# A rotation's swapped halves written by the eviction instead of by DMA, with stores and loads moved around it

**Trace summary.** How to read it: one execution, slowest core, us unless ns; L and a number is a source line. 1 busy time by engine, 2 the same in 40 slices (tenths; PEclk the granted TensorE clock), 3 DMA queues, 4 the chain that set the end, 5 groups by cost and what they waited for, 6 DMA issues and landing times.

```text
span 3372.1 us, 50212 instructions
## 1 busy us (share of the span) xinstructions
PE 3230.6 (96%) x19286; PEld 2905.1 (86%) x19286; DVE 1700.6 (50%) x3073; ACT 948.8 (28%) x1698; POOL 953.0 (28%) x690
## 2 busy tenths in 40 slices
PE   6999988799999999999999999989999999999998
PEld 3988887566789999999999879966678999999997
DVE  4746355565476555555583442246545733333335
ACT  3132111475352111111131311137644311111112
POOL 1312322131232333333322124212213233333332
PEclk8999998899999999999999999989999999999999
DMA  5513567623212222222222115662331111111112
GB/s 210 184 41 112 167 191 235 196 69 89 52 51 82 76 87 81 81 86 75 77 74 77 34 50 165 201 190 65 74 82 41 35 45 44 50 44 44 50 44 71
DMA packets 135685, 313.55 MB, mean 93 GB/s; under 512 B 52972, under 2 KB 73524, under 8 KB 132448
## 3 DMA queue, kind: packets, MB, share of 16 engines
q1 hardware_dynamic: 90848, 224.38, 22.2%
q10 hardware_dynamic: 44672, 86.93, 7.7%
HBM read 240.14 MB, written 57.90 MB: 88 GB/s over the span
## 4 chain that ended last, share of the span: by engine, by line
PE 84%; DVE 6%; ACTq 3%; DMA 3%; ACT 1%; issue 1%; SPq 1%; POOL 1%; DVEq 0%; POOLq 0%; PEldq 0%
PE ps L1374 22%; PE ps L1345 19%; PE ps L1286 10%; PE ps L1009 6%; PE ps L1065 4%; PE ps L1263 4%; PE ps L1156 4%; PE ps L1219 3%; PE ps L1199 3%; PE ps L991 2%; DMA crossed<-straight 1%; PE ps L1033 1%; DVE tn L2024 1%; PE ps L1321 1%; DVE ada_out L1936 1%
## 5 line engine op out<-in xcount | busy, mean ns | idle before, releaser
L755 POOL CAST w_hi<-raw 128x1024 fp32r<-128x1024 f32 x212 | 230.4, 1087 | 1908.8 <-PEq L1380 447.2
L2209 DVE SCALAR_TENSOR_TENSOR x<-ps,mod,x 128x352 f32<-128x352 f32 (+2 forms) x768 | 353.5, 488 | 431.5 <-PE ps L1374 351.6
L1374 PE MATMUL ps<-act_hi,w_hi 128*128 128x352 f32 x1536 | 496.0, 323 | 0.0
L1374 PE MATMUL ps<-act_hi,w_lo 128*128 128x352 f32 x1536 | 492.6, 321 | 0.0
L1374 PE MATMUL ps<-act_lo,w_hi 128*128 128x352 f32 x1536 | 492.1, 320 | 0.0
L1345 PE MATMUL ps<-h_hi,w_hi 128*128 128x352 f32 x1344 | 433.5, 323 | 0.0
L1345 PE MATMUL ps<-h_hi,w_lo 128*128 128x352 f32 x1344 | 430.7, 320 | 0.0
L1345 PE MATMUL ps<-h_lo,w_hi 128*128 128x352 f32 x1344 | 430.4, 320 | 0.0
L1847 ACT ACTIVATE relu_b<-ps,consts 128x352 f32<-128x352 f32 x192 | 106.3, 554 | 1103.5 <-PE ps L1345 1084.4
L1286 PE MATMUL ps<-pT,vb 128*128 128x512 f32 (+5 forms) x1080 | 399.3, 459 | 0.0
L2273 DVE TENSOR_REDUCE pm<-ps 128x1 f32<-128x512 f32 (+4 forms) x468 | 251.5, 548 | 273.3 <-PE ps L1156 188.6
(11 more groups left out here) (221 smaller groups left out, 6097.4 us busy)
## 6 DMA issues: line engine op xcount, KB each, us to landing
raw<-in_w SPq DMA_DIRECT2D x212, 512.0 KB, 3.6
ada_next<-in_w_ada SPq DMA_DIRECT2D x48, 512.0 KB, 4.3
ada_w<-in_w_ada SPq DMA_DIRECT2D x24, 512.0 KB, 5.9
kb<-scr_k SPq DMA_DIRECT2D x36, 328.0 KB
kb<-scr_k SPq DMA_DIRECT2D x60, 164.0 KB
qb<-scr_q SPq DMA_DIRECT2D x36, 264.0 KB
ada_nat<-in_w_ada_first SPq DMA_DIRECT2D x8, 1024.0 KB, 20.3
qb<-scr_q SPq DMA_DIRECT2D x60, 132.0 KB
```

The costliest lines, as they stand in the source:

```text
L755: pool.tensor_copy(hi, raw[:, uc % 2, 0:width]).then_inc(pool_hi, 1)
L1374: last = mm(ps[:, i % 6, 0:GW], w[:, k * 256 + o * 128:k * 256 + o * 128 + 128], (act_lo if low else act_hi)[:, k * T + g * GW:k * T + (g ...
L2209: last = v.scalar_tensor_tensor(xs, ps[:, bank, a - g * GW:b - g * GW], gs, xs, ALU.mult, ALU.add)
```

**Starting point.**

| | us |
|---|---|
| runs | 3377.46, 3373.7, 3374.22 |
| median | 3374.22 |
| the profiled execution, its own time | 3373.88 |
| its span, first to last instruction | 3372.1 |
| TensorE busy | 3230.6 (96%) |
| VectorE busy | 1700.6 (50%) |
| ScalarE busy | 948.8 (28%) |
| GpSimd busy | 953.0 (28%) |
| chain that ended last: TensorE's share | 84% |
| chain: DMA `crossed<-straight` | 1% |

**Computes.**

```python
def _rope(x, pos):
    half = x.shape[-1] // 2
    ...
    x1, x2 = xf[..., :half], xf[..., half:]
    return jnp.concatenate([x1 * cos - x2 * sin, x1 * sin + x2 * cos], axis=-1).astype(x.dtype)

def _trunk_layer(...):
    h = _rmsnorm(x, norm1_g) * (1.0 + sc1) + sh1
    mix, new_state = _token_mixers(h, ...)        # retention, forgetting ("fox") and diff attention
    x = x + g1 * (mix @ w_out)
    h = _rmsnorm(x, norm2_g) * (1.0 + sc2) + sh2
    x = x + g2 * (jnp.square(jax.nn.relu(h @ w_up)) @ w_down)
```

**Patch.** The diff heads' q and k features are laid out anew, in the weights, the cached keys, the rope table and the output's unpacking: first halves of all four components in partitions 0 to 63, second halves in 64 to 127. Each PSUM bank is then evicted three times by ScalarE, once straight and twice with the halves of partitions crossed, and the eight DMAs go. A component's rows are now two pieces of 16 partitions, so its stack is loaded by 14 DMAs instead of 8. The DMA of the first row maxima is issued before the last two tiles' stores; the last store moves into the attention, after slot 3. Of the twenty early ring entries the four that follow the first turn move from before VectorE's lo part of tile 10 to behind it. The residual x comes back to SBUF in eight pieces between stack loads instead of in one DMA. One modulation block moves from behind tile 10 to behind tile 5 (`ADA_PROJ`).

```diff
@@ -142,6 +142,7 @@
 DIVIDE_AT = {37: range(14), 38: (14,), 40: (15,), 41: (16,)}
 INVERSES = 2 * (COMPS - 1) + 3
 ROW_AT = 9
+STORE_AT = 3
 EXPS = NP + 1
 
 
@@ -155,7 +156,8 @@
     return {2: [8], 3: [9], 4: [10], 5: [11], 7: [12], 9: [13], 11: [14], 12: [15], 13: [16], 14: [17]}.get(u, [])
 
 
-STACK_DMAS = {2: 8, 1: 9}
+X_AFTER = [2, 3, 4, 5, 7, 9, 11, 12]
+STACK_DMAS = {2: 14, 1: 9}
 
 
 def stacked(u):
@@ -180,6 +182,7 @@
 FOX_Q0 = PROJ_BASE + 12
 RET_V_FREE = [MLP_BASE + 5, NU - 3, NU - 2]
 EARLY_RING = [q for q, e in enumerate(RING) if e[0] < -2]
+EARLY_TURN = RING_INDEX["turn", 0, 0]
 EARLY_UNIT = [(FOX_Q0 + 4 + y // 3, y % 3) for y, n in enumerate([4, 3, 3, 3, 3, 99]) for _ in range(n)][:len(EARLY_RING)]
 
 
@@ -200,7 +203,7 @@
 
 ADA_BACK, ADA_PER = [8, 24], 6
 ADA_RET = [9 + n for n in range(8)]
-ADA_PROJ = [1, 1, 1, 1, 1, 1, 2, 2, 2, 2, 1, 0]
+ADA_PROJ = [1, 1, 1, 1, 1, 2, 2, 2, 2, 2, 0, 0]
 ADA_MID = 9
 ADA_RING = 3
 ADA_SLOT = [n % ADA_SLOTS for n in range(8)] + [n % ADA_SLOTS for n in range(24)]
@@ -595,17 +598,20 @@
                 sem = stk_in[u % 6]
                 if m == 2:
 
-                    def part(src, which):
-                        return src[n, which, 32 * a:32 * a + 32]
+                    def part(src, which, y):
+                        r = 64 * y + 16 * a
+                        return src[n, which, r:r + 16]
 
                     k, q = kb[buffer_of(u)], qb_[buffer_of(u)]
-                    sp.dma_start(k[0:32, :].bitcast(F32), part(scr_k, 0)).then_inc(sem, 16)
-                    sp.dma_start(k[32:64, :].bitcast(F32), part(scr_k, 1)).then_inc(sem, 16)
-                    sp.dma_start(k[64:96, :].bitcast(F32), part(scr_k, 0)).then_inc(sem, 16)
+                    for y in range(2):
+                        r = 16 * y
+                        sp.dma_start(k[r:r + 16, :].bitcast(F32), part(scr_k, 0, y)).then_inc(sem, 16)
+                        sp.dma_start(k[32 + r:48 + r, :].bitcast(F32), part(scr_k, 1, y)).then_inc(sem, 16)
+                        sp.dma_start(k[64 + r:80 + r, :].bitcast(F32), part(scr_k, 0, y)).then_inc(sem, 16)
+                        sp.dma_start(q[r:r + 16, 0:T].bitcast(F32), part(scr_q, 0, y)).then_inc(sem, 16)
+                        sp.dma_start(q[32 + r:48 + r, 0:T].bitcast(F32), part(scr_q, 0, y)).then_inc(sem, 16)
+                        sp.dma_start(q[64 + r:80 + r, 0:T].bitcast(F32), part(scr_q, 1, y)).then_inc(sem, 16)
                     sp.dma_start(k[96:106, :].bitcast(F32), scr_rows[0:10]).then_inc(sem, 16)
-                    sp.dma_start(q[0:32, 0:T].bitcast(F32), part(scr_q, 0)).then_inc(sem, 16)
-                    sp.dma_start(q[32:64, 0:T].bitcast(F32), part(scr_q, 0)).then_inc(sem, 16)
-                    sp.dma_start(q[64:96, 0:T].bitcast(F32), part(scr_q, 1)).then_inc(sem, 16)
                     sp.dma_start(q[96:104, 0:T].bitcast(F32), scr_rows[10:18, 0:T]).then_inc(sem, 16)
                 else:
                     f, r = 2 * ((u - DIFFS) % 3), slice(64 * a, 64 * a + 64)
@@ -664,6 +667,10 @@
                         if w == DIFFS:
                             sp.wait_ge(f_rows, (li + 1) * 32)
                         stack_load(li, w)
+                    if li == 0 and u in X_AFTER:
+                        k = X_AFTER.index(u)
+                        sp.wait_ge(ada_done, 2 * sum(ADA_BACK))
+                        sp.dma_start(x[:, k * T:(k + 1) * T], scr_x[:, k * T:(k + 1) * T]).then_inc(x_back, 16)
                     for p in range(2, 6):
                         if u == last_of(p - 2) + 1:
                             sp.wait_ge(pv, li * SLOTS + u * NP)
@@ -1647,6 +1654,17 @@
                     act.dma_start(q[r0 + y:r0 + y + 1, :].bitcast(F32).rearrange("o (t c) -> o t c", t=QT),
                                  nm_row[9 * y:9 * y + 9, u % 2, :].bitcast(F32)).then_inc(nm_in[u % 2], 16)
 
+            def store_of(li, n):
+
+                p, y = divmod(n, 2)
+                m, j = (2, p) if p < 3 else (1, p - 3)
+                act.wait_ge(qk_lo, li * 12 + n + 1)
+                if y:
+                    act.dma_start(O["k"][m - 1][li * PAIRS + j], out32[1][:, 0:T]).then_inc(k_out[p], 16)
+                dst, sem = (scr_k, k_out[p]) if y else (scr_q, q_out[p])
+                act.dma_start(dst[li * 6 + p, 0], hi32[y][:].bitcast(F32)).then_inc(sem, 16)
+                act.dma_start(dst[li * 6 + p, 1], lo32[y][:].bitcast(F32)).then_inc(sem, 16)
+
             def project(li):
 
                 begin(act, li, PROJ)
@@ -1657,6 +1675,15 @@
 
                     act.wait_ge(p_ps, item[0] + 1)
                     A(dst, ps[0:r, bank_of(item[0] - li * P_ITEMS), 0:width], ACT.Copy, scale=scale).then_inc(p_kept, 1)
+                    item[0] += 1
+
+                def evict_both(g, scale):
+
+                    act.wait_ge(p_ps, item[0] + 1)
+                    bank, cols = bank_of(item[0] - li * P_ITEMS), slice(g * GW, (g + 1) * GW)
+                    A(straight[:, cols], ps[:, bank, 0:GW], ACT.Copy, scale=scale)
+                    A(crossed[0:64, cols], ps[64:128, bank, 0:GW], ACT.Copy, scale=scale)
+                    A(crossed[64:128, cols], ps[0:64, bank, 0:GW], ACT.Copy, scale=scale).then_inc(p_kept, 1)
                     item[0] += 1
 
                 def finish(n):
@@ -1676,14 +1703,7 @@
 
                 def store(n):
 
-                    p, y = divmod(n, 2)
-                    m, j = (2, p) if p < 3 else (1, p - 3)
-                    act.wait_ge(qk_lo, li * 12 + n + 1)
-                    if y:
-                        act.dma_start(O["k"][m - 1][li * PAIRS + j], out32[1][:, 0:T]).then_inc(k_out[p], 16)
-                    dst, sem = (scr_k, k_out[p]) if y else (scr_q, q_out[p])
-                    act.dma_start(dst[li * 6 + p, 0], hi32[y][:].bitcast(F32)).then_inc(sem, 16)
-                    act.dma_start(dst[li * 6 + p, 1], lo32[y][:].bitcast(F32)).then_inc(sem, 16)
+                    store_of(li, n)
 
                 for m in (2, 1):
                     first = 0 if m == 2 else 6
@@ -1715,27 +1735,27 @@
                         scale = 1.0 if y else (HD // 2) ** -0.5 if m == 2 else HD ** -0.5
                         if m == 2:
                             if li or n:
-                                act.wait_ge(rot_in, (li * 6 + n) * 128)
                                 act.wait_ge(rot_c, li * 6 + n)
+                                act.wait_ge(qk32, li * 6 + n)
                         elif not y and n >= 2:
                             act.wait_ge(qk_lo, li * 12 + n - 1)
-                        dst = straight if m == 2 else out32[y]
                         for g in range(GROUPS):
-                            evict(dst[:, g * GW:(g + 1) * GW], GW, 128, scale)
+                            if m == 2:
+                                evict_both(g, scale)
+                            else:
+                                evict(out32[y][:, g * GW:(g + 1) * GW], GW, 128, scale)
                             if n > first and g == 1:
                                 finish(n - 1)
+                                if n == 11:
+                                    row_load(li, 0)
+                            if n == 11 and g == 2:
+                                finish(11)
                             if n > first and g == 2:
                                 store(n - 1)
-                        if m == 2:
-                            act.wait_ge(p_kept, item[0])
-                            if li or n:
-                                act.wait_ge(qk32, li * 6 + n)
-                            for b in range(0, 128, 32):
-                                act.dma_start(crossed[b:b + 16, :], straight[b + 16:b + 32, :]).then_inc(rot_in, 16)
-                                act.dma_start(crossed[b + 16:b + 32, :], straight[b:b + 16, :]).then_inc(rot_in, 16)
-                row_load(li, 0)
-                finish(11)
-                store(11)
+
+            def project_end(li):
+
+                store_of(li, 11)
                 done()
 
             def attend(li):
@@ -1817,6 +1837,8 @@
                 for s in range(SLOTS):
                     u, i = divmod(s, NP)
                     exps(s)
+                    if s == STORE_AT:
+                        project_end(li)
                     if s in HIGH_AT:
                         high(HIGH_AT.index(s))
                     if (u, i) in SQUARED_AT:
@@ -2280,7 +2302,7 @@
                 else:
                     b, g = divmod(u, 3)
                     if u == 0 and li == 0:
-                        dve.wait_ge(x_back, 32)
+                        dve.wait_ge(x_back, 16 + 16 * len(X_AFTER))
                     residual(u, b * T, g, lambda c: mod_of[li][:, 16 + b, c:c + 1], r_used, bank)
                 if what != "out":
                     last.then_inc(r_used, 1)
@@ -2309,13 +2331,12 @@
                             dve.wait_ge(k_out[(p - 1) % 6], (li + (p > 0)) * 48)
                         out = out32[y][:, 0:T]
```

(31 more changed lines are left out.)

**After the run.** The kernel now needs 1.2% less time.

The changed kernel takes 3335.2 us (median of four runs) against 3375.18 us for the kernel before, run beside it (3374.22 us had been measured when the prediction was written). That is 40.0 us less: the ratio is 0.9878, its 95% interval 0.9866 to 0.989. The profiled execution's span went from 3372.1 to 3333.9 us.

The account below looks back on a forecast made before the run. The prediction took TensorE to be held up by the chain of rotated tiles between projections and attention. First layer 33 us and second layer 16 us made 49 us, so 3325 us, range 3306 to 3345 us.

Parts of the forecast that it names:

- The main cause: Projections into attention: TensorE idles because each diff tile's rotation passes through eight DMAs, whose last landing alone takes 4.83 us.
- ScalarE has the room: Added half-tile evictions stay off TensorE's path: ScalarE is lightly used there and the tile's round falls to about TensorE's own.
- The stall of the diff tiles: First layer, first stretch of 17 us: TensorE loses nearly none of its 5 us of idle time any more.
- a part of 6 us of clock: First layer, projections into attention: some 6 us more gained from the clock, granted at 0.80 to 0.90.
- The later stall of layer 0: First layer, the other two stretches: some 14 of 26 us of TensorE's idle time go.
- Row maxima and residual in layer 0: Maxima sent before the last stores save 5 us of a 6.62 us landing; residual in pieces saves 3 us at attention's start.
- "8 us" for the wait for the row maxima: Second layer: 8 us taken off TensorE's 11.1 us wait for the row maxima.
- the rotated tile and the clock (5 and 3 us): Second layer: 5 us of the 5.7 us wait for the rotated tile, and 3 us of clock.
- The strongest case for slower, longer queues of ScalarE and SyncE: Weights and stacks land later, costing each layer some 10 us more than the rotation returns: about 3394 us; slower 0.02.

**Why the prediction came out right in sum, and where it missed.**

The forecast was 3325 us with 3306 to 3345 us around it; 3335.2 us was measured. It held that DMAs of the rotation kept TensorE waiting, which is the main cause, but it put the gain at 49 us and 40.0 came. That the time still fell well inside the range is in part luck: one term was far too small and others too large.

**The main cause: right.** With the crossed evictions, the new layout and its stack loads alone the kernel took 3347.51 us, 26.1 us less than before; with everything but these it took 3361.99 us, 11.6 us less. The chain that ended last held a landing of `crossed<-straight` of 2.4 to 5.8 us in eleven of the twelve diff tiles before, after 5 to 6 us of issues, and holds none now. The DMAs cost time by their place between a tile's eviction and the release of the buffers that the next eviction needs. With as many DMAs issued again, of the same element counts but to DRAM and waited for by no tile, the kernel took 3336.99 us: their load cost some 3 us at most. A cost of writing SBUF alone would not show there.

**ScalarE has the room: right.** An eviction of 128 x 352 takes 464 ns in the trace and each crossed one of 64 x 352 takes 461 or 456 ns, so half the partitions are no cheaper, and a tile costs ScalarE nine such instructions. That is about 4.1 us per tile, where TensorE needs 68.86 / 6 = 11.5 us for it. The Trainium skill, "ScalarE: Activation LUTs", in the section on what a table load costs, puts an instruction with immediate operands at 186 ns and 0.833 ns per element of a partition, an estimate of 479 ns for 352; the trace agrees within 15 ns.

**The stall of the diff tiles: under-sized.** The step "TensorE to lose nearly none of the 5 us of the first stretch" looked at only 17 us of it, 463 to 480 us. Over 371 to 480 us the idle time was 12.7 us and became 0.3, and the clock returned from 0.94 to 1.00 of 2.4 GHz: 659 products in place of 560. The first of the fox heads' q and k tiles starts at 480.08 instead of 495.82 us, 15.7 us earlier, where the step gives 5 us and a part of 6 us of clock.

**The later stall of layer 0: over-sized.** The same step took 14 of 26 us of idle time off the stretches from 515 to 600 us. From that first q and k tile to the last fox tile only 2.3 us more were gained, 18.0 in all. Up to the last fox tile TensorE was idle for 16.3 us from 515 us on, and is for 13.4 us now, at a mean clock of 0.85: being earlier, it meets the same hold-up, weights queued in SyncE behind the stack loads and behind loads of modulation blocks that wait for VectorE (8.3 us), and row maxima behind such blocks on VectorE (5.1 us). The other 9.4 of the 26 us lay past the last fox tile: from 590 to 600 us TensorE was busy for 0.63 of 10 us. That was the wait for the first row maxima, for which the prediction adds 5 us of its own, so these two terms overlap. The prediction also took a row of 8.92 us in SyncE's queue for the issue of a stack load; it is the issue of a copy of the values (`vb<-scr_v`), and takes 1.64 us now. By the two profiled spans layer 0 gave 26.9 us where 33 were forecast, layer 1 11.3 us where 16 were.

**Row maxima and residual in layer 0: about right in sum.** 5 and 3 us were put down; from the last fox tile to the MLP 8.9 us were gained. With the residual in one DMA again the kernel took 3341.59 us, 6.4 us more, so the residual was under-sized and the maxima, with what their removal uncovered, over-sized.

**Layer 1: the step that failed is "8 us" for the wait for the row maxima.** The wait itself, 11.1 us, went away. But a stack can only be loaded once the projections have released its memory, and TensorE, which starts the attention at once now, waits 5.4 us for the third component's stack (5.7 us in layer 0). From layer 1's first value tile to its last fox tile 8.5 us were gained, as forecast for the rotated tile and the clock (5 and 3 us); from there to the end 4.4 us. From layer 0's MLP to layer 1's first value tile the lead shrank by 1.6 us, and no run shows why. The removed wait had hidden that load: with the rotation changed alone and the maxima late, no wait for a stack showed among the large ones.

**The strongest case for slower, longer queues of ScalarE and SyncE, was a real cost of a wrong size.** It was put at 10 us more per layer than the rotation returns. With stacks in eight DMAs instead of fourteen, the same bytes and rows, the kernel took 3326.09 us, some 8 us less over both layers. Whether the number of issues or the load on the DMA engines costs this stays open: with eight, a weight behind the stacks was issued 5.8 us earlier but took 11.29 us to land instead of 7.54.

How the rows are ordered in a DMA matters more than the count: with the two halves as the source's outermost dimension, eight DMAs took 3510.83 us, with the 16 rows outermost 3326.09 us. The Trainium skill, "DMA: Bandwidth & Descriptors", in the section on why a DMA increments its semaphore by 16, says that such a DMA runs on the largest number of engines up to 16 that divides the slowest dimension of both sides. By that rule it is 2 engines in the slow form and 16 in the fast one; the slow form's DMA share of 0.26 while TensorE starved agrees with it, though the count of engines itself was not measured.

**What to carry to other kernels.**

A copy between partitions that stands between an eviction and the next tile's buffers is worth an eviction written crosswise straight from PSUM, if the layout can put the partners in large blocks and the evicting engine has time left per tile; count the time per tile, not the share over the span. When a wait is removed, ask what was being loaded in its shadow, and take only the difference as gain. Before adding up the idle time of a stretch and a wait, check that the wait does not lie in the stretch. When rows are fetched in a strided pattern by one DMA, try the dimension of 16 or more outermost: it was the fast form here.

**What the runs showed that was not expected.**

- A source of 2 x 16 rows took 3510.83 us for the kernel, one of 16 x 2 rows 3326.09 us, the same bytes in both.
- A load of 4.5 KB took 10.39 us to land when 4224 KB had been issued by another queue some 3 us before; the like load of the component ahead of it, in the same run, took 4.61 us.
- The two profiles already differ by 1.4 us ahead of all that was changed: the same 240 products begin at 106.91 us before and at 108.29 us after. So 1 or 2 us between single profiles mean nothing.
